# x loaded directly behind the memory, ahead of the first weight tiles, in a two-layer streaming encoder

## The diff under test

The load of x (128 partitions x 16 KB on cores 0 to 6, 2 MB; 512 KB on core 7) is issued directly behind the two halves of the memory. Before, it stood behind weight tiles 0 and 1 (512 KB each) and four small tables (consts 288 KB, sink 6 KB, buckets 32 KB, rel_bias 3 KB). Nothing else changes.

```diff
         sp.dma_start(gains[:, :, :, :], ...).then_inc(S("gains_in"), 16)
         load_mem()
+        sp.dma_start(x_tok[:, :, :], a["x"][:, :, 0:NK]).then_inc(S("x_in"), 16)
         load_tile(0)
         load_tile(1)
         for dst, src in ((consts[:, :], a["consts"]), (sink[:, :], a["sink"]), (bt[0:NBUCKET, :], a["buckets"]), (rb[0:NBUCKET, :], a["rel_bias"])):
             sp.dma_start(dst, src).then_inc(S("consts_in"), 16)
-        sp.dma_start(x_tok[:, :, :], a["x"][:, :, 0:NK]).then_inc(S("x_in"), 16)
         for w in range(2, LEAD):
             load_tile(w)
```

## The computation

```python
for i in range(DEPTH):                                  # DEPTH = 2
    hp = rmsnorm(xp, pre_norm[i])                       # 512 tokens x 1024
    hs = rmsnorm(xs, pre_norm[i])                       # 64 tokens x 1024
    mk_p, mv_p = project_mem(mem_prompt, mem_norm[i], w_mem_kv[i])   # rmsnorm(mem) @ w, 256 tokens
    if i % N_MIXERS == 0:
        q_p, k_p, v_p, qm_p, z_p = split_cols(hp @ w_in_a[j], widths)
        o_p = sb_prompt(q_p, k_p, v_p)                  # stick-breaking, 12 heads of 128
    else:
        q_p, k_p, v_p, qm_p, z_p = split_cols(hp @ w_in_b[j], widths)
        o_p = swa_prompt(q_p, k_p, v_p, bias_p, sinks[j])
    om_p = mem_attend(qm_p, mk_p, mv_p)
    xp = xp + rmsnorm(gate_out(o_p, om_p, z_p, w_out[i]), post_norm[i])
    ...                                                 # the sample's tokens alike
```

## Where the time went without the edit

| | before |
|---|---|
| time, median of 3 runs | 542.01 us (541.43 to 544.64) |
| profiled execution: time | 539.0 us |
| profiled execution: span of the slowest core (core 4) | 537.5 us |
| spans of all cores | 528.5 to 537.5 us |
| TensorE (matmul) busy, core 4 | 471.0 us, 88% |
| VectorE busy | 340.3 us, 63% |
| ScalarE busy | 221.5 us, 41% |
| GpSimd busy | 256.4 us, 48% |
| chain that ended last, by engine | TensorE 68%, VectorE 15%, DMA 7% |

### Its profile

The page is one execution under the profiler, slowest core; times in us unless marked ns, Lnnn a source line. Parts: engine busy times, 40 slices in busy tenths (PEclk is TensorE's granted clock), DMA queues, the critical chain, the costliest instruction groups (busy, mean ns, idle before and its releaser), DMA issues.

```text
span 537.5 us, 8886 instructions; the slowest of 8 cores (528.5 to 537.5 us)
## 1 busy us (share of the span) xinstructions
PE 471.0 (88%) x3154; PEld 440.7 (82%) x3154; DVE 340.3 (63%) x501; ACT 221.5 (41%) x296; POOL 256.4 (48%) x103
## 2 busy tenths in 40 slices
PE   0773999997997999999999999796999986899971
PEld 0673999996996899999999999796988985788971
DVE  2895211178516567777666676765694998869762
ACT  1654111134205444444444444356234345665510
POOL 0269743378205544444454555555214486536430
PEclk9996999998998899999999999999799998889785
DMA  6972222385127232535333334677295999954001
GB/s 181 327 243 80 80 81 79 102 254 194 41 79 207 80 133 98 202 116 199 117 103 113 114 116 163 211 229 224 80 303 138 333 321 336 340 196 182 1 2 25
DMA packets 29539, 86.31 MB, mean 161 GB/s; under 512 B 5304, under 2 KB 9968, under 8 KB 29360
## 3 DMA queue, kind: packets, MB, share of 16 engines
q1 hardware_dynamic: 29488, 85.66, 48.9%
HBM read 82.18 MB, written 4.64 MB: 162 GB/s over the span
## 4 chain that ended last, share of the span: by engine, by line
PE 68%; DVE 15%; DMA 7%; issue 4%; ACT 2%; SPq 1%; POOL 0%; DVEq 0%; ACTq 0%; POOLq 0%
PE ps L670 67%; DMA prompt_w<-weights 3%; DMA prompt_x_tok<-x 3%; DVE prompt_rstd L1291 2%; DMA prompt_w_in<-weights 2%; PE ps L673 1%; DVE prompt_u L1457 1%; DVE prompt_yT L1295 1%; DVE prompt_mem_silu L1414 1%; DVE prompt_sig L1412 1%; DVE prompt_w_lo L1324 1%; DVE prompt_mem_p L1413 1%; DVE prompt_mem_p L1412 1%; ACT prompt_prob L1265 1%; DVE prompt_sig L1413 1%
## 5 line engine op out<-in xcount | busy, mean ns | idle before, releaser
L644 POOL TENSOR_TENSOR prompt_w_lo<-prompt_w_in,prompt_w_hi 128x1024 fp32r<-128x1024 f32 x75 | 189.2, 2546 | 204.1 <-ACT prompt_w_hi L1090 121.2
L670 PE MATMUL ps<-prompt_h,prompt_w_hi 128*128 128x384 f32 (+1 forms) x448 | 137.1, 379 | 3.0 <-DVE prompt_mem_q L1394 2.6
L1090 ACT ACTIVATE prompt_w_hi<-prompt_w_in 128x1024 fp32r<-128x1024 f32 x88 | 91.0, 1051 | 75.9 <-DMA prompt_w_in<-weights 75.8
L670 PE MATMUL ps<-prompt_h,prompt_w_lo 128*128 128x192 f32 (+1 forms) x352 | 102.6, 292 | 0.0
L670 PEld LDWEIGHTS ps<-prompt_h,prompt_w_hi 128*128 128x128 f32 x448 | 84.8, 191 | 11.1 <-issue 3.4
L664 POOL TENSOR_TENSOR prompt_w_lo<-prompt_w,prompt_w_hi 128x1024 fp32r<-128x1024 f32 x24 | 67.0, 2802 | 55.1 <-ACT prompt_w_hi L1232 55.1
L670 PEld LDWEIGHTS ps<-prompt_h,prompt_w_lo 128*128 128x128 f32 x352 | 67.5, 192 | 4.6
L670 PE MATMUL ps<-prompt_w_hi,prompt_h 128*128 128x256 f32 x384 | 69.5, 283 | 0.0
L670 PEld LDWEIGHTS ps<-prompt_w_hi,prompt_h 128*128 128x128 f32 x384 | 60.0, 192 | 0.4 <-issue 0.4
L1232 ACT ACTIVATE prompt_w_hi<-prompt_w 128x2048 fp32r<-128x2048 f32 x24 | 45.4, 1907 | 30.7 <-PE ps L670 18.4
L670 PE MATMUL ps<-prompt_w_lo,prompt_h 128*128 128x256 f32 x192 | 54.3, 283 | 0.0
(11 more groups left out here) (184 smaller groups left out, 908.8 us busy)
## 6 DMA issues: line engine op xcount, KB each, us to landing
prompt_w_in<-weights SPq DMA_DIRECT2D x88, 512.0 KB, 4.3
prompt_w<-weights SPq DMA_DIRECT2D x26, 1024.0 KB, 12.7
prompt_mem_tok<-mem SPq DMA_DIRECT2D x4, 512.0 KB, 6.4
prompt_x_tok<-x SPq DMA_DIRECT2D x1, 2048.0 KB, 14.7
bias_full<-bias_rows SPq DMA_DIRECT2D x1, 1152.0 KB
prompt_bias<-bias_full SPq DMA_DIRECT2D x2, 576.0 KB, 11.0
out_mk<-prompt_mem_kT SPq DMA_DIRECT2D x2, 512.0 KB, 8.0
out_mv<-prompt_mem_v SPq DMA_DIRECT2D x2, 512.0 KB, 10.2
```

What stands on the lines that cost most here:

```text
L644: G.tensor_tensor(w_lo[:, s, :, :], w_in[:, s, :, :], w_hi[:, s, :, :].bitcast(F32), ALU.subtract).then_inc(S("w_lo_done"), 1)
L670: return nc.tensor.matmul(out, lhs, rhs, start=start, stop=True, skip_group_check=True)
L1090: A(w_hi[:, w % RING, :, :], w_in[:, w % RING, :, :], ACT.Copy).then_inc(S("w_hi_done"), 1)
```

## A guess before measuring

The prediction took ScalarE's and VectorE's work in fixed order as the bound where the change acts, not TensorE or the x load. 542.0 + 4.5 us of delay (0.46 us saving already taken off) = 546.5 us, between 543.5 and 549.0.

## Measured

Run time went up by 0.8%.

With x directly behind the memory the kernel took 547.44 us (median of 20 runs), against 543.48 us for the kernel before (20 runs): a ratio of 1.008, 95% interval 1.0058 to 1.0101, slower by 0.8%. The prediction was 546.5 us, between 543.5 and 549.0.

What follows compares the result with a forecast made beforehand.

Steps and rivals of the forecast that it cites:

- an earlier x gives back about 0.5 us: VectorE's wait for x ahead of its square: it idled only 0.46 us there, so about 0.5 us can be saved.
- tile 0 lands at 18.4 to 20.0 us: Load queue: 2.1 MB of x run ahead of weight tile 0, so ScalarE takes it 4.2 to 5.8 us later.
- The rival that the prediction named: DMA engines serve x and tile 0 side by side, tile 0 landing by about 14 us: 541.5 us; no separate chance given.
- squares, sums and the norm of x move by 3.7 to 5.3 us, say 4.5: ScalarE's and VectorE's ordered work behind tile 0 slides by tile 0's delay less 0.46 us: 3.7 to 5.3 us.
- nothing behind gives the delay back: After the norm of x: everything is released by what went before, so the 4.5 us stay, slower by 0.8%.

## Afterwards

### Why the prediction was right, and what it left out

The main cause: 2 MB of x ahead of weight tile 0 kept ScalarE waiting for that tile, 6.4 us on core 4, and ScalarE's list holds the square of the memory behind it, VectorE's list the sum of the memory, the casts and the square and sum of x behind that. So the sum of x, which the norm and all projections of x wait for, came 4.6 us later (26.6 in place of 22.0 us after the memory, mean of cores 0 to 6), and the kernel was slower by 0.8%. Holding ScalarE up by three extra operations of 5.9 us in all, with no load moved, brought the same delay (26.7 us) and 4.7 us on the cores' mean span, where the change has 5.3.

Point by point:

- Predicted: an earlier x gives back about 0.5 us, as VectorE idled only 0.46 us for it on core 4. Measured there: ScalarE took tile 0 at 19.82 us in place of 14.23, 5.59 later, and VectorE squared x 5.11 later; 0.48 us came back. x landed 5.4 us earlier, and more than 10 us before VectorE reached it. The other cores differ: VectorE had idled 0 to 1.72 us for x on cores 0 to 6, 1.1 on average, and from ScalarE's start on tile 0 (5.7 us later) to the sum of x (4.6 us later) 1.2 us came back.
- Predicted: tile 0 lands at 18.4 to 20.0 us. It landed at 19.74. The Trainium skill, "DMA: Bandwidth & Descriptors", section "Queues, rings and completion order", states that on each DMA engine descriptors are consumed in ring order, though a later one may finish its write before an earlier one; in this trace the two transfers landed in the order of their issue, x issued at 4.02 and landed at about 17.4 us, tile 0 issued at 4.50 and landed at 19.74. The rival that the prediction named, both served side by side with tile 0 still there by 14 us, did not happen.
- Predicted: squares, sums and the norm of x move by 3.7 to 5.3 us, say 4.5. TensorE's sum of x began 4.6 us later on average, 5.04 on core 4. The average came this close partly by luck: tile 0's delay was larger than the middle of its range (5.7 us against 5.0), and so was what the earlier x gave back (1.2 us against 0.46). The step rests on each engine keeping to its list, which the trace shows: the square of the memory began at 20.79 us, right behind the conversion of tile 0, though its data had been there since about 11 us. The Trainium skill, "TensorE: Matmul & The Clock Gate", section "Architectural detail: the array is 16× 32×32, not 1× 128×128", calls the queues of ScalarE and VectorE strictly first in, first out, and the trace agrees.
- Predicted: nothing behind gives the delay back, 546.5 us. Measured 547.44 us by the median, and 546.3 us as the ratio 1.008 times the 542.01 us that the forecast began from. In the end nothing was given back, but the delay did not pass on unchanged: TensorE's first matmul on the normed x began 4.2 us later than before (mean of cores 0 to 6, counted from the memory), the 41st 5.45 us later, and the 400th still 5.45. On core 4 the first came only 2.2 us later, since the kernel before had waited 8.51 us for a weight tile of the memory just ahead, and the 41st 4.7 us.
- Left out: TensorE's clock behind its waits. On core 4 TensorE now idles 4.11 us for the sum of x, where it idled 2.47, and then runs its two matmuls in 2.05 us in place of 1.10. The windows of core 4, first of the kernel before, then of the changed one (window: length, busy us of TensorE, of its weight loads, of VectorE, ScalarE and GpSimd (instructions), granted clock, DMA share, GB/s), show the granted clock around it:

```profile
33.00:38.00 5.00, 4.95 (x36) 4.51 (x37) 5.00 (x9) 3.22 (x4) 1.25 (x1) 1.00 0.61 205
```

```profile
33.00:38.00 5.00, 0.98 (x8) 0.78 (x7) 5.00 (x2) 0.00 (x0) 1.98 (x1) 0.80 0.91 241
38.00:43.00 5.00, 4.91 (x17) 3.90 (x18) 4.76 (x8) 2.67 (x4) 0.26 (x1) 0.52 0.64 195
```

  The stretch that begins with the sum had a granted clock of 1.00 (2.4 GHz) before and of 0.52, nearly all of it at the lower level of 1.2 GHz, after. It came with the later sum and not with the moved loads: with ScalarE held up and no load moved, the pair took 2.04 us there too, after a wait of 4.12. A second stretch at the lower clock follows TensorE's wait for GpSimd ahead of the first matmul on the normed x, and that one reaches the end. Core 4, the last long wait ahead of these matmuls and the window in which they begin, in the kernel before and then in the changed one:

```profile
51.27 0.55 PE L670 MATMUL ps<-prompt_w_hi,prompt_mh_hi 128*128 128x256 f32 x1 [8.51 <-POOL prompt_w_lo L644]
59.00:65.00 6.00, 6.00 (x52) 6.00 (x51) 1.92 (x3) 2.00 (x2) 2.38 (x2) 1.00 0.49 176
```

```profile
61.23 0.55 PE L670 MATMUL ps<-prompt_w_hi,prompt_h 128*128 128x256 f32 x1 [5.47 <-POOL prompt_w_lo L644]
61.00:67.00 6.00, 5.77 (x28) 5.80 (x29) 0.20 (x1) 0.82 (x1) 6.00 (x3) 0.52 0.01 4
```

  Before, the wait lay ahead of the memory's last tiles on four of the seven cores, and the first 40 matmuls on the normed x took 4.80 us there; on the other three, as on all seven cores of the changed kernel, it lay right ahead of these 40 (4.9 to 6.2 us), and they took 6.2 to 7.5 us. The mean grew from 5.5 to 6.8 us, and that 1.3 us is the step from 4.2 to 5.45. So the loss on the mean span, 5.3 us, is above the 4.6 us of the sum of x.

That x in its new place costs in itself, by crowding the queues, is refuted: with tile 0 alone put back ahead of x the mean span was 1.7 us above the kernel before in place of 5.3, and with tile 0 alone moved behind x, and x nearly where it was, 8.7 us above. That TensorE's late first matmul is what costs is refuted for the larger part: with the squares and sums freed from tile 0, the first matmul was still at 21.5 us, against 21.1 with the change, and the kernel took 544.62 us, 1.001 times the kernel before (0.9948 to 1.0075), with a mean span 2.3 us above it. What was left in these runs lies mostly with the tables and tile 1, which stood behind x as well: VectorE idled 3.0 to 4.1 us for the tables there, and with tile 0 put back, TensorE's first matmul being as early as before, 1.7 us remained. The late matmuls can have added about 0.6 us to that (2.3 less 1.7), an amount that the spread of the runs does not settle.

### What to carry to other kernels

Before a load is brought forward, look for who waits for it last: on core 4 ScalarE idled some 5 us for x here, but only VectorE's 0.46 us were on the way to the end. Then cost what the load is put in front of, by its bytes at the measured throughput, and follow that tile through the ordered list of the engine that takes it; a small tile at the head of a list is worth more than a large one that is used three steps later. If a large load must come early, the work that does not need the delayed tile has to move ahead of it in the engines' lists too.

### What the runs showed of the hardware

The clock behind the same wait was not the same: in the kernel before, TensorE idled 2.47 us ahead of the sum of x on core 4 and ran the two matmuls in 1.10 us, and idled 2.47 us on core 1 and took 2.04; on core 6 it idled 4.13 us and took 1.50. After the waits of 3.8 to 4.2 us in the changed kernel all seven prompt cores took 2.04 or 2.05 us.

The first 40 matmuls on the normed x took 4.80 us on every core of these two executions where TensorE came to them without a wait (four cores, all in the kernel before), and 6.2 to 7.5 us on the ten where it had idled 4.9 to 6.2 us right ahead of them.
